# Adding the two band halves of the probabilities before one ones-matmul, with six output buffers and seven weight slots

**Trace summary.** The page is one execution under the profiler, slowest core; times in us unless marked ns, Lnnn a source line. Parts: engine busy times, 40 slices in busy tenths (PEclk is TensorE's granted clock), DMA queues, the critical chain, the costliest instruction groups (busy, mean ns, idle before and its releaser), DMA issues.

```text
span 4763.3 us, 64896 instructions; the slowest of 8 cores (4723.3 to 4763.3 us)
## 1 busy us (share of the span) xinstructions
PE 4663.0 (98%) x24018; PEld 2228.6 (47%) x24018; DVE 1607.2 (34%) x1806; ACT 1394.1 (29%) x2424; POOL 294.9 (6%) x560
## 2 busy tenths in 40 slices
PE   6999999988999999999999999999999999999999
PEld 3544445544455455555444444444444444444444
DVE  3446650112555555655424433210121111101111
ACT  4534430034455555555412233210011001001100
POOL 0000000000011111111110000000000000000000
PEclk9999999999999999999999999999999999999999
DMA  8685567775666556565486666435534544454354
GB/s 203 173 132 91 104 98 106 128 118 95 125 113 131 118 132 137 110 138 110 106 211 137 145 178 180 166 145 191 192 144 168 185 177 159 162 196 168 146 190 144
DMA packets 225766, 696.94 MB, mean 146 GB/s; under 512 B 96944, under 2 KB 109232, under 8 KB 200752
## 3 DMA queue, kind: packets, MB, share of 16 engines
q0 software_dynamic: 57536, 455.12, 39.8%
q1 hardware_dynamic: 167920, 237.67, 17.1%
HBM read 727.70 MB, written 185.20 MB: 192 GB/s over the span
## 4 chain that ended last, share of the span: by engine, by line
PE 94%; DMA 3%; ACT 1%; SPq 1%; issue 0%; DVE 0%; DVEq 0%; ACTq 0%
PE bank L494 22%; PE bank L1030 19%; PE bank L1055 19%; PE bank L395 10%; PE bank L804 7%; PE bank L967 5%; PE bank L903 5%; PE bank L899 2%; PE bank L749 1%; PE bank L509 1%; PE bank L700 1%; PE bank L754 1%; DMA oTd<-ost 1%; DMA xt<-xe 1%; SPq L857 1%; DMA vn_a<-vst 1%
## 5 line engine op out<-in xcount | busy, mean ns | idle before, releaser
L494 PE MATMUL bank<-hO,w 128*128 128x512 bf16 x3968 | 915.9, 381 | 12.8 <-DVE Qt L519 12.8
L1030 PE MATMUL bank<-h2T,ws 128*128 128x512 bf16 x4096 | 886.0, 379 | 2.1 <-ACT h2T L950 2.1
L1055 PE MATMUL bank<-uT,ws 128*128 128x512 bf16 x4096 | 884.7, 379 | 0.0
L1030 PEld LDWEIGHTS bank<-h2T,ws 128*128 128x128 bf16 x4096 | 401.1, 98 | 486.7 <-issue 4.7
L1055 PEld LDWEIGHTS bank<-uT,ws 128*128 128x128 bf16 x4096 | 400.8, 98 | 483.3
L494 PEld LDWEIGHTS bank<-hO,w 128*128 128x128 bf16 x3968 | 382.4, 98 | 446.2 <-issue 23.6
L1036 ACT ACTIVATE rt<-bank 128x512 f32<-128x512 f32 x256 | 152.8, 597 | 1394.2 <-PE bank L1030 1394.2
L804 PE MATMUL bank<-hO,w 128*128 128x512 bf16 x2048 | 476.6, 379 | 0.0
L1038 DVE SCALAR_TENSOR_TENSOR uT<-bank,rt 128x512 bf16<-128x512 f32 x256 | 177.1, 692 | 711.2 <-ACT rt L1036 711.2
L519 DVE SCALAR_TENSOR_TENSOR kst<-bank,gvec,rb 128x512 bf16<-128x512 f32 (+1 forms) x154 | 293.3, 1904 | 254.7 <-ACT rb L513 249.2
L395 PE MATMUL bank<-w,hO 128*128 128x512 bf16 (+1 forms) x1472 | 304.1, 363 | 10.7 <-DVE vst L406 10.7
(11 more groups left out here) (100 smaller groups left out, 3443.9 us busy)
## 6 DMA issues: line engine op xcount, KB each, us to landing
ws<-w1c POOLq DMA_DIRECT2D x64, 2048.0 KB, 8.2
ws<-w2c POOLq DMA_DIRECT2D x64, 2048.0 KB, 8.9
w<-w_in POOLq DMA_DIRECT2D x115, 512.0 KB, 8.1
xt<-xe SPq DMA_DIRECT2D x32, 1024.0 KB, 6.3
w1c<-w_ff POOLq DMA_DIRECT2D x64, 512.0 KB, 7.5
w2c<-w_ff POOLq DMA_DIRECT2D x64, 512.0 KB, 7.1
gz<-zst POOLq DMA_DIRECT2D x128, 256.0 KB, 3.7
gt<-gz SPq DMA_DIRECT2D x128, 256.0 KB, 4.3
```

Source lines behind the costliest of these rows:

```text
L494: fns = [(lambda e, k=k: e.matmul(psum[bi][:, 0:n], lhsT=wt[:, 128 * k:128 * k + 128], rhs=hB[:, k, :] if last else hsl(k, t0, n), start=( ...
L1030: fns = [(lambda e, k=k, ci=ci, bi=bi, wt=wt, tsl=tsl: e.matmul(psum[bi][:, :], lhsT=wt[:, 512 * k + 128 * ci:512 * k + 128 * ci + 128], r ...
L1055: fns = [(lambda e, j=j, bi=bi, wt=wt: e.matmul(psum[bi][:, :], lhsT=wt[:, 128 * j:128 * j + 128], rhs=uT[:, j, :], start=(j == 0), stop=( ...
```

**Old kernel.**

| what | value |
|---|---|
| time before, median of 3 runs | 4761.61 us (lowest 4761.35) |
| profiled execution: its time | 4764.82 us |
| profiled execution: span of the slowest core (core 5) | 4763.3 us |
| spans of the 8 cores | 4723.3 to 4763.3 us |
| mean granted TensorE clock of the cores | 0.994 to 0.998 |
| TensorE (PE) busy | 4663.0 us, 98% |
| VectorE (DVE) busy | 1607.2 us, 34% |
| ScalarE (ACT) busy | 1394.1 us, 29% |
| chain that ended last | PE 94%, DMA 3%, ACT 1% |

**Reference program.**

```python
s = einsum(q, band(k)) * HEAD_DIM ** -0.5          # 128 queries x (previous, current) block
s = where(valid, s + alibi_bias, -inf)
p = exp(s - m)
denom = sum(p, axis=-1)                             # over both blocks; plus exp(sink - m) in mixer B
o = einsum(p.astype(v.dtype), band(v)) / denom
```

```python
merged = gate_a * (o_a @ w_branch_a) + gate_b * (o_b @ w_branch_b)
x = x + merged @ w_out
x = x + square(relu(rmsnorm(x) @ w_ff1)) @ w_ff2
```

**Modification.** In each attention step the two halves of the probabilities (previous and current block, 512 columns each in `PT`) are added on VectorE into a new bfloat16 tile `PS`, and the denominators come from one ones-matmul over `PS` instead of two that accumulate over the halves of `PT`. The output buffers `ost` become six instead of three. Three of them and one `PS` lie where the eighth weight slot was, so that the ring keeps seven slots from the attention stage on; the second `PS` lies behind `PT`. The last four pieces of `w_out` are confined to slots 4 to 6.

```diff
-        pieces.append([w_out[n], 2048, None if n < 12 else (4, 5, 6, 7)])
+        pieces.append([w_out[n], 2048, None if n < 12 else (4, 5, 6)])
...
-    ld.retire([8, 9, 10])
+    ld.retire([7, 8, 9, 10])
...
-    NOST = 3
-    ost = [A.at(f"ost{i}", [128, 512], BF16, RX + 12288 + 1024 * i) for i in range(NOST)]
+    NOST = 6
+    ost = [A.at(f"ost{i}", [128, 512], BF16, (RX + 12288 + 1024 * i) if i < 3 else (W0 + 28672 + 1024 * (i - 3)))
+           for i in range(NOST)]
+    PS = [A.at(f"PS{i}", [128, 512], BF16, (W0 + 31744, off + 20480)[i]) for i in range(2)]
+    B_PS = [Buf(f"PS{i}") for i in range(2)]
...
+    for b in B_ost[3:] + [B_PS[0]]:
+        b.inherit(slots[7][1])
...
+        P.op("dve", lambda e: e.tensor_tensor(out=PS[p][:], in0=PT[p][:, 0:512], in1=PT[p][:, 512:1024], op=ALU.add),
+             reads=B_PT[p], writes=[B_PS[p]])
...
-        fns = [(lambda e, role=role: e.matmul(psum[7][:, :], lhsT=ones[:], rhs=PT[p][:, 512 * role:512 * role + 512],
-                                              start=(role == 0), stop=(role == 1))) for role in range(2)]
-        P.group("pe", fns, reads=[B_ones] + B_PT[p], writes=[bank[7]])
+        P.group("pe", [lambda e: e.matmul(psum[7][:, :], lhsT=ones[:], rhs=PS[p][:], start=True, stop=True)],
+                reads=[B_ones, B_PS[p]], writes=[bank[7]])
...
+    wring[1][1].inherit(*B_ost[3:], B_PS[0])
```

More of the change, by code:

```diff
@@ L592, in build_program @@
     PT = [A.at(f"PT{i}", [128, 1024], BF16, off + 16384 + 2048 * i) for i in range(2)]
-    assert off + 20480 <= HAL + 65536
+    assert off + 21504 <= HAL + 65536
     Qt = [A.at(f"Qt{i}", [128, TOWN], BF16, RX + 4096 * i) for i in range(3)]
-    NOST = 3
-    ost = [A.at(f"ost{i}", [128, 512], BF16, RX + 12288 + 1024 * i) for i in range(NOST)]
+    NOST = 6
[3 more added lines that the diff above has]
+    B_PS = [Buf(f"PS{i}") for i in range(2)]
     Ep = [A.at(f"Ep{i}", [128, 512], F32, RX + 15360 + 2560 * i) for i in range(2)]
@@ L610, in build_program @@
     B_zst = [Buf(f"zst{i}") for i in range(2)]
-    in_halo = list(B_Kt.values()) + list(B_Vt.values()) + B_Oc + B_Dc + B_PT[0] + B_PT[1]
+    in_halo = list(B_Kt.values()) + list(B_Vt.values()) + B_Oc + B_Dc + B_PT[0] + B_PT[1] + B_PS
     for b in in_halo:
@@ L654, in build_program @@
         b.inherit(*B_kst, *[w[1] for w in wx], B_hB)
+    assert 7 not in [ld.where[i] for i in range(pc[0], ld.next)]
+    for b in B_ost[3:] + [B_PS[0]]:
+        b.inherit(slots[7][1])
     for b in B_zst + B_Dc:
```

**Estimate beforehand.** The prediction took TensorE to bound the attention stage, busy 1150.65 of 1169.00 us. From 4761.6 us it took 34.5 us for the matmul and 22 us for the buffers, giving 4705 us, range 4684 to 4734.

**Outcome.** Faster: a run takes 0.85% less time than it did.

The changed kernel took 4722.35 and 4724.77 us, the kernel before 4761.35, 4761.61 and 4767.72 us. The ratio is 0.9915, with a 95% interval of 0.9896 to 0.9933: about 40 us less.

A forecast was written before the change was run, and what follows sets the result against it.

The forecast's parts named there:

- The removed matmul: Attention stage, TensorE: one 128x512 ones-matmul fewer in each of 160 steps, 0.216 us each, 34.5 us saved in all.
- The addition at no cost: Attention stage, VectorE: one bfloat16 addition a step, at most 114 us more beside 664 us; nothing counted in the time.
- the bound of 0.71 us: Attention stage, VectorE: upper bound for one addition, taken from a multiplication of the same 512 columns.
- The buffers: Attention stage: six output buffers end stalls behind late stores, most of TensorE's 18.35 idle us plus about 5, together 22 us.
- The strongest rival: Attention stage: addition delays outputs and query tiles on VectorE, TensorE waits 0.6 us a step, about 4800 us; no own chance.

**Why the prediction was right, and which term was too large.**

The forecast was 4705 us, within 4684 to 4734; measured were 4722 to 4725 us, where the kernel before took 4761 to 4768 us. The main cause of the gain of about 40 us is the one that was named first: one of the two ones-matmuls of each step left TensorE, which was busy 98% of the stage, and that was worth 0.203 us a step, some 32 us in 160 steps. The variants named below were timed apart from these two kernels, on a chip where the kernel before took 4756.4 us.

**The removed matmul: 34.5 us forecast, right.** Two kernels with six buffers and no addition, one with two ones-matmuls per step and one with a single one, took about 4748 us (four of six runs; 4771 and 4775 us in the other two) and about 4718 us. From the first to the last output, 148 steps apart, it was 1065.4 and 1035.4 us: 0.203 us a matmul, 32.4 us for 160. The forecast took 0.216 us from pairs of matmuls in the trace. The Trainium skill, "TensorE: Matmul & The Clock Gate", section "Wait — 56ns, not 53.3ns?", gives 215.7 ns from start to start at 512 columns and the higher clock; the trace agrees in the long groups, 3.45 us for 16. The removed matmul, the second of a pair, was worth a little less.

**The addition at no cost: right.** It takes 0.425 us on VectorE, below the bound of 0.71 us that was taken from the multiplications. VectorE's busy time in the stage rose from 664.00 to 728.75 us, and TensorE waited for none of it: leaving the addition out, with the denominators taken from the current block alone, gave 1033.7 to 1035.5 us between the outputs, against 1033.6 to 1035.3 us with it. The matmul that reads the sum comes a scores group and a projection of 3.45 us later in program order, and that is room enough. The Trainium skill, "VectorE: DVE Perf Modes", section "The perf-mode tier table", has `tensor_tensor` at twice the rate for bfloat16 operands in SBUF and at the plain rate for float32. The trace agrees in the order but not in the factor: 0.425 us for the bfloat16 sum and 0.692 us for the output product of two float32 tiles, 1.6 times as long.

**The buffers: 22 us forecast, about 8 to 11 us of time; this is the term that was mis-sized.** The stalls went as forecast: VectorE's 31.3 us behind stores became none. In the stage of the stalled core this was worth 17 to 18.5 us, a little less than the forecast had: between the outputs it took 1082.4 us, against 1063.9 us on a core without stalls and 1065.4 us with six buffers. The forecast counted most of TensorE's 18.35 idle us of the stage, but 4.6 of them lay behind output writes, and those 4.6 us are there after the change too.

The larger error is the step from the stalled core's stage to the kernel's time. With six buffers and both ones-matmuls the kernel took 4747 to 4751 us in four runs against 4756.4 us, and with the two slower runs counted no gain is clear. With three buffers and one ones-matmul it took 4729 us, against about 4718 us for six buffers without the addition. The rest was given back at the end of the stage, where all head outputs are read back while TensorE works off 20 gate projections, some 69 us. Before the change TensorE waited there 0 to 9.8 us by core, 3.7 us on the slowest; after it 4.5 to 10.0 us, 10.0 us on the slowest. The first 8 matmuls behind that wait took 3.57 us, where 16 take 3.45 us later: after 10.0 idle us TensorE went on at the lower of its two clock levels, and the granted clock of 2290 to 2400 us averaged 0.95 of the higher. The part behind the last output became 8.6 us longer on the slowest core. Keeping 24 gate projections for the end removed the wait on all cores and gave 4706 to 4709 us, where six buffers with 20 of them, without the addition, took 4716 to 4719 us. The wait and what hung on it was thus worth 10 of the 18 us that the forecast missed. The range held because the forecast called this term uncertain and left room for it.

**What the forecast left out** is that the stalls had also spread the cores. The last output was written between 2320.5 and 2354.5 us before, and between 2297.4 and 2304.4 us after. Eight read-backs of 12.6 MB now start almost together. That this is what makes them later fits the runs: where the last outputs of the cores lay 23 us apart (three buffers, one ones-matmul) and 34 us apart (before), the wait was 3.5 and 4.1 us in the mean of the cores, and in the three kernels with six buffers and 20 gate projections kept back, where they lay 7 to 10 us apart, 5.2 to 7.3 us. It was not tried by itself, and single cores waited up to 9.8 us before the change too.

**The strongest rival**, that the addition holds up outputs and query tiles on VectorE and TensorE waits 0.6 us a step, would have shown as waits of TensorE for query tiles; these went from 12.8 us on the slowest core to none on any core.

**What to carry to other kernels.**

Where two matmuls with the same stationary matrix of ones only sum two tiles, add the tiles on an engine with room and sum once: it is worth the moving columns of one matmul per step as long as the matrix engine bounds the stage and other work stands in its queue between the addition and its reader. A stall that is removed on the slowest core is worth the distance to the next limit, not its own length: look at the other cores, and at the next transfer that must end in time once the stage is shorter. Work that covers such a transfer has to be sized again after each gain ahead of it.

**What was not expected of the hardware.**

- The sum of two bfloat16 tiles of 128x512 took 0.425 us on VectorE, where a product of two float32 tiles of that shape took 0.692 us; 0.71 us had been allowed for it.
- Between kernels that differ in it alone, a second ones-matmul of 512 columns was worth 0.203 us, a little less than the 0.216 us by which matmuls follow one another in a long group.
- Stores of 128 KB that land in 4 us in the median took up to 23.0 us on the slowest core after the change, and with six buffers nothing waited for one. With three buffers, before, the longest took 17.7 us on the slowest core, and VectorE waited 31.3 us behind six of them.
- In a run with six buffers and two ones-matmuls, two of the eight cores came out of the wait for the read-back at a granted clock of 0.77 to 0.85 for some 200 us, where another core, after a longer wait, was back at 1.00 from the second 50 us on. These two cores were the slowest, 4771.1 and 4773.2 us, where the others took 4734.2 to 4747.3 us. What decides it is open.
